# Attention over values with the values held stationary on two halves of the array

**Profiler page.** How to read it: one execution, slowest core, us unless ns; L and a number is a source line. 1 busy time by engine, 2 the same in 40 slices (tenths; PEclk the granted TensorE clock), 3 DMA queues, 4 the chain that set the end, 5 groups by cost and what they waited for, 6 DMA issues and landing times.

```text
span 1058.8 us, 13761 instructions
## 1 busy us (share of the span) xinstructions
PE 978.1 (92%) x4688; PEld 536.9 (51%) x4688; DVE 583.6 (55%) x1178; ACT 260.0 (25%) x583; POOL 274.7 (26%) x402
## 2 busy tenths in 40 slices
PE   3789999999987989999999999879999999999994
PEld 0344555555455655666777677455333344444331
DVE  1455555555566556557676666673644444444542
ACT  1232222222242222223232332103111111111210
POOL 4122222222240111011011000302444425444253
PEclk9789999999999889999999999879999999999997
DMA  9794443443153322112121101697889999999891
GB/s 314 284 407 171 152 152 143 152 152 118 54 183 73 115 88 78 72 70 96 35 90 40 51 20 41 282 387 257 339 335 356 365 413 370 367 363 350 333 336 53
DMA packets 69373, 213.35 MB, mean 202 GB/s; under 512 B 24747, under 2 KB 28478, under 8 KB 53942
## 3 DMA queue, kind: packets, MB, share of 16 engines
q1 hardware_dynamic: 46336, 181.82, 45.9%
q0 software_dynamic: 19440, 26.79, 7.4%
q10 hardware_dynamic: 3526, 3.85, 1.1%
HBM read 190.22 MB, written 65.97 MB: 242 GB/s over the span
## 4 chain that ended last, share of the span: by engine, by line
PE 62%; DMA 17%; DVE 9%; issue 5%; POOL 5%; ACT 1%; ACTq 1%; SPq 0%; DVEq 0%; POOLq 0%
PE bank L1173 14%; PE bank L1345 11%; DMA residual_scratch<-acc,ids 9%; PE bank L1126 8%; PE bank L1552 6%; PE bank L1287 6%; PE bank L1315 5%; PE bank L1578 3%; DMA xg<-ffn_input_scratch,ids 3%; PE bank L1254 2%; DMA out<-acc,ids 2%; PE bank L1138 2%; PE bank L1154 2%; DMA grope<-in_g_knorm 1%; PE bank L1184 1%
## 5 line engine op out<-in xcount | busy, mean ns | idle before, releaser
L1552 PE MATMUL bank<-WGU,xT 128*32 128x512 f32 (+2 forms) x832 | 190.5, 594 | 1.5 <-DVE xT L2596 1.1
L1173 PE MATMUL bank<-W_in,hT 128*128 128x512 f32 (+3 forms) x480 | 172.9, 543 | 3.3 <-DMA W_in<-in_w_in 3.3
L940 POOL TENSOR_SCALAR st<-st 128x1 f32<-128x1 f32 (+5 forms) x76 | 17.6, 231 | 504.2 <-DVEq L1930 219.0
L1173 PEld LDWEIGHTS bank<-W_in,hT 128*128 128x128 f32 (+1 forms) x480 | 80.1, 185 | 91.3 <-issue 84.5
L1552 PEld LDWEIGHTS bank<-WGU,xT 128*32 128x32 f32 (+2 forms) x832 | 69.7, 139 | 103.0 <-issue 103.0
L1345 PE MATMUL bank<-W_out,mT 128*128 128x512 f32 (+1 forms) x288 | 115.4, 564 | 0.1
L1578 PE MATMUL bank<-WD,hidT 128*32 128x512 f32 (+2 forms) x416 | 99.5, 604 | 2.7 <-DVE hidT L2612 2.7
L1315 PEld LDWEIGHTS bank<-vall,probT 128*128 128x128 f32 x616 | 76.9, 192 | 15.7 <-issue 14.6
L1287 PE MATMUL bank<-kT,qT 104*128 104x512 f32 (+5 forms) x224 | 80.3, 497 | 0.7 <-ACTq L1799 0.6
L2372 DVE COPY probT<-bank 128x512 f32<-128x512 f32 (+3 forms) x92 | 50.8, 552 | 54.6 <-PE bank L1126 47.7
L1315 PE MATMUL bank<-vall,probT 128*128 128x64 f32 (+1 forms) x616 | 78.9, 273 | 0.0
(11 more groups left out here) (316 smaller groups left out, 1309.7 us busy)
## 6 DMA issues: line engine op xcount, KB each, us to landing
WGU<-in_w_gate_e SPq DMA_DIRECT2D x32, 1024.0 KB, 9.2
WGU<-in_w_up_e SPq DMA_DIRECT2D x32, 1024.0 KB, 12.7
WD<-in_w_down_e SPq DMA_DIRECT2D x32, 1024.0 KB, 7.9
ada_w<-in_w_ada SPq DMA_DIRECT2D x24, 1024.0 KB, 7.7
kbuf<-k_scratch SPq DMA_DIRECT2D x12, 384.0 KB, 5.1
xbuf<-in_x_prompt SPq DMA_DIRECT2D x8, 512.0 KB, 3.7
W_in<-in_w_in SPq DMA_DIRECT2D x2, 2048.0 KB, 19.3
W_out<-in_w_out SPq DMA_DIRECT2D x1, 4096.0 KB, 20.6
```

Of the source, the lines that this page charges most:

```text
L1173: ins = mm(out, hT[:, place_of[t] % 2, k, :R], W_in[:, k, c0 + c.start:c0 + c.stop], start=(k == 0), stop=(k == KD - 1))
L1552: ins = mm(out[c:c + n], xT[:, k, c:c + n], WGU[LOADS.index(x) % SLOTS][:, :, k, :], start=(k == 0), stop=(k == KD - 1))
```

**Old kernel.**

| what | value |
|---|---|
| median of 3 runs | 1063.41 us |
| profiled execution, its own time | 1060.52 us |
| its span | 1058.8 us |
| PE busy | 978.1 us, 92% |
| DVE busy | 583.6 us, 55% |
| ACT busy | 260.0 us, 25% |
| POOL busy | 274.7 us, 26% |
| mean granted TensorE clock | 0.965 of full speed |

**Task.**

```python
def chunk_causal_attend(q, q_pos, k, v, k_pos):
    s = jnp.einsum("bqhd,bkhd->bhqk", q.astype(jnp.float32), k.astype(jnp.float32)) * (QK_DIM ** -0.5)
    mask = (k_pos[None, :] // CHUNK) <= (q_pos[:, None] // CHUNK)
    s = jnp.where(mask[None, None], s, -jnp.inf)
    p = jax.nn.softmax(s, axis=-1)
    return jnp.einsum("bhqk,bkhd->bqhd", p, v.astype(jnp.float32)).astype(v.dtype)
...
    att = mla_attend(q, q_pos, k, v, k_pos).reshape(B, S, ATT_WIDTH)
...
    merged = jnp.concatenate([rms_norm(att, lw["g_out_attn"]), rms_norm(gm, lw["g_out_gmlp"])], axis=-1)
    return merged @ lw["w_out"], ckv_new, krope_new, v_rows
```

**Patch.** From prompt tile 3 on (step group 4, since the sample is 0), `O` makes the value block the stationary operand and the turned probabilities the moving one. Even key blocks accumulate in partitions 0 to 63 of the bank, odd ones in partitions 64 to 127, so the bank holds two partial sums of the attention turned, 64 value columns by 128 queries, for four heads at a time. After heads 0 to 3 and after heads 4 to 7 ScalarE copies the bank to `oT`, TensorE multiplies `oT` with `both` (two 64x64 identities above one another), which turns it back and adds the halves, and VectorE divides by the row sums from a ring bank. The scaling of the rows moves from step 1 to step 2 of the next tile.

```diff
+    both = sb("both", [P, VD])
+    oT = sb("oT", [P, 4, P])
...
+    FIRST_TURNED = 4
+
+    def values_held(s):
+
+        return s >= FIRST_TURNED
...
+        if values_held(s) and h == 5:
+            work += [("attention", s, 0)]
+        if s and values_held(s - 1) and h == 1:
+            work += [("attention", s - 1, 1)]
...
-    closing = [("W_out", LAST - 1, 4), ("W_out", LAST - 1, 5), ("mT", LAST, 0), ("W_out", LAST - 1, 6), ("W_out", LAST, 0)]
+    closing = [("W_out", LAST - 1, 4), ("attention", LAST, 1), ("W_out", LAST - 1, 5), ("mT", LAST, 0), ("W_out", LAST - 1, 6), ("W_out", LAST, 0)]
...
             if h == 0 and s:
-                pe.wait_ge(s_Ofree, s)
+                pe.wait_ge(s_Ofree, min(s, FIRST_TURNED))
+            if values_held(s):
+                if h % 4 == 0 and 2 * (s - FIRST_TURNED) + h // 4:
+                    pe.wait_ge(s_oT, 2 * (s - FIRST_TURNED) + h // 4)
+                for b, r in bl:
+                    j = b % 2
+                    ins = mm(psum[7][j * VD:(j + 1) * VD, (h % 4) * P:(h % 4 + 1) * P], vall[:, b, h * VD:(h + 1) * VD], probT[:, u % 2, b],
+                             start=(b < 2), stop=(b + 2 >= len(bl)))
+                if h == 3:
+                    ins.then_inc(s_half, 1)
             wide = len(heads_of(t, h)) * VD
-            for b, r in bl:
+            for b, r in [] if values_held(s) else bl:
                 ins = mm(psum[7][:, h * wide:(h + 1) * wide], probT[:r, u % 2, b], vall[:r, slot0(t) + b, h * wide:(h + 1) * wide],
                          start=(b == 0), stop=(b == len(bl) - 1))
...
+        def attention(s, half):
+
+            pe.wait_ge(s_oT, 2 * (s - FIRST_TURNED) + half + 1)
+            ps = b2.claim(pe, ("attn", seq[s], half))
+            for j in range(4):
+                ins = mm(ps[:, j * VD:(j + 1) * VD], oT[:, j], both[:], start=True, stop=True)
+            b2.full(ins, ("attn", seq[s], half))
...
+        def attention_copied(s, half):
+
+            if half:
+                act.wait_ge(s_heads, s + 1)
+                b2.read(act, ("attn", seq[s], 0))
+            else:
+                act.wait_ge(s_half, s - FIRST_TURNED + 1)
+                if s > FIRST_TURNED:
+                    b2.read(act, ("attn", seq[s - 1], 1))
+            A(oT[:], psum[7][:].rearrange("p (h n) -> p h n", n=P), ACT.Copy).then_inc(s_oT, 1)
+
         prep(0)
         for s, h in STEPS:
             exps(s, h)
+            if values_held(s) and h == 5:
+                attention_copied(s, 0)
+            if s and values_held(s - 1) and h == 1:
+                attention_copied(s - 1, 1)
...
+        attention_copied(LAST, 1)
         router_exponentials(1, 0, EARLY)
         turned("mT1", LAST)
...
+        def attention_half(s, half):
+
+            c, n = sums(s) + 4 * half, slice(half * GW // 2, (half + 1) * GW // 2)
+            tag = ("attn", seq[s], half)
+            if nkeys(seq[s]) > 512:
+                do(V.tensor_tensor(st2[:, c:c + 4], st2[:, c:c + 4], st2[:, c + 8:c + 12], ALU.add))
+            do(V.reciprocal(st2[:, c:c + 4], st2[:, c:c + 4]))
+            ps = b2.read(dve, tag)
+            last_read(V.tensor_tensor(attn[:, n].rearrange("p (h n) -> p h n", n=VD), ps[:, 0:GW // 2].rearrange("p (h n) -> p h n", n=VD),
+                                      bcast(st2[:, c:c + 4].unsqueeze(2), [P, H // 2, VD]), ALU.mult), tag, b2)
+            if half:
+                do(V.tensor_tensor_reduce(junk_v2[:], attn[:], attn[:], 1.0 / GW, 0.0, ALU.mult, ALU.add, st2[:, 42:43]))
+                signal(s_ms)
...
-            if s and h == 0:
+            if s and h == 0 and not values_held(s - 1):
                 attention_rows(s - 1)
-            if s and h == 1:
+            if s and h == (2 if values_held(s - 1) else 1):
                 attention_scale(s - 1)
+            if s == 3 and h == 0:
+                do(V.tensor_tensor(both[:], ident[:, 0:VD], ident[:, VD:P], ALU.add))
...
-        attention_rows(LAST)
+        attention_half(LAST, 1)
         attention_scale(LAST)
```

More of the change, by code:

```diff
@@ L288, in build_in @@
     route_base = cursor[0]
+    cursor[0] = gate_base + 5 * D
+    both = sb("both", [P, VD])
+    cursor[0] = route_base - 4 * (512 + 24)
+    oT = sb("oT", [P, 4, P])
+    cursor[0] = route_base
     TT9 = NT + 1
@@ L527, in build_in @@
     s_heads = sem("tile_heads_done")
+    s_half = sem("first_half_of_heads_done")
+    s_oT = sem("turned_attention_copied")
     s_fold = sem("attend_constants_then_router_weights_then_expert_order_then_early_bases_ready")
@@ L623, in uses @@
             return [("rb", 1)]
+        if work == "attention":
+            return [(("attn", t, part), 1)]
         if work == "rankA":
@@ L1474, in _ @@
                    "W_out": out_, "h2T": lambda s, i: h2T_(s), "router": lambda s, i: router(s), "fold": lambda s, i: fold(),
-                   "x2T": x2T_, "x2router": x2_router, "rankA": lambda s, i: rankA(), "rankB": lambda s, i: rankB()}
+                   "attention": attention, "x2T": x2T_, "x2router": x2_router, "rankA": lambda s, i: rankA(), "rankB": lambda s, i: rankB()}
         freed(4)
@@ L2434, in work @@
                 fold()
+            if name == "attention":
+                attention_half(of, part)
             if name == "rankA":
```

**Outcome.** Run time went up by 0.91%.

The changed kernel takes 1072.81 us (median of 8 runs, 1068.04 to 1076.13) where the kernel before takes 1062.80 us (8 runs, 1057.68 to 1068.48). The ratio is 1.0091, with a 95% interval of 1.0067 to 1.0115: about 9.7 us slower. The profiled execution took 1074.67 us, its span is 1072.8 us. The forecast was 1057 us with a range of 1049 to 1067 us.

What follows compares the result with a forecast made beforehand. The prediction took TensorE to bound the kernel in the attention stage. It summed -18 us saved, +8.6 us for turning back and +3 us of waits to about -6.5 us, and predicted 1057 us, range 1049 to 1067 us.

Steps and rivals of the forecast that it cites:

- 18 us saved by the halves: Products with the values, prompt tiles 3 to 7: 480 passes, some 52 us, fall to 34 us on two overlapping halves.
- 8.6 us of products: Turning back adds 8 products per tile, 80 passes of the old shape at 0.11 us each.
- 2 to 4 us of waits: The new ScalarE copy ahead of awaited work, and the last tile's chain at the end, together cost this much.
- TensorE bounds the stage, so what it issues less shows nearly in full: Middle of the attention stage: TensorE is busy 59.2 of 60 us at full clock, so fewer passes there save time.
- VectorE's free quarter of the time: In the middle of the attention stage, VectorE was said to have a quarter of its time free.
- a chain with little beside it: At the end, the last tile's copy, products and product with the sums; part of the 2 to 4 us.
- The way to the other side: Halves overlap little: nothing saved, 8.6 us and some 6 us of waits remain, about 1078 us; slower by over 1% 0.10.

**Why the prediction was wrong.**

The main cause of the measured outcome: turning the attention back costs more than holding the values on halves saves. With the turning back alone, on the old products, the kernel takes 1.0122 times the time before (1.0088 to 1.0156), about 13 us more; with the halves alone, without the turning back, 0.9926 times (0.9899 to 0.9953), about 8 us less; with both 1.0091 times, about 9.7 us more. In one stretch of the profiles, from the turning of tile 3's queries to the last tile's merged rows (245.1 us before), they add up to within half a microsecond: +14.7 us and -7.4 us against +7.6 us for the change.

The forecast was 6.5 us less: 18 us saved by the halves, 8.6 us of products and 2 to 4 us of waits paid for the turning back. The step that failed is the first: the 18 us, and that they show nearly in full. They came to 12.0 us of TensorE's work and 7.4 us of time, which is 10.6 of the 14 us between the forecast and the stretch. The cost of turning back, 14.7 us where 11.6 was forecast, is 3.1 us more of it.

- **TensorE bounds the stage, so what it issues less shows nearly in full.** This half of the failed step is worth 4.6 us. It was read from an average, 59.2 of 60 us busy, and VectorE's free quarter of the time was taken for a reserve at every place. In the changed kernel TensorE works 1.3 us less in the stretch and the stretch is 7.6 us longer; its idle time rose from 4.4 to 13.3 us. Once a tile, two steps after its last product, VectorE and ScalarE work off a queue that starts when a piece of the output projection ends. In the kernel before, TensorE got there almost as that queue ended (0.4 us of idle time or less in the later tiles), so the reserve was next to nothing. There the changed kernel waits. In the timelines of the last tile's step, the kernel before, then the changed one:

```profile
627.58 1.89 PE L1315 MATMUL bank<-vall,probT 128*128 128x64 f32 x16
...
630.19 1.90 PE L1315 MATMUL bank<-vall,probT 128*128 128x64 f32 x16
...
632.49 1.06 PE L1126 MATMUL bank<-ident,merged 128*128 128x128 f32 x8 [0.40 <-DVE probT L2372]
```

```profile
633.13 1.09 PE L1336 MATMUL bank<-probT,vall 128*64 128x128 f32 x16
633.33 0.69 DVE L2210 TENSOR_TENSOR tmp<-bank,bc_next 128x512 f32<-128x512 f32 x1
...
634.17 1.22 DVE L2214 TENSOR_TENSOR x_att<-x_att,tmp 128x1024 f32<-128x1024 f32 x1
...
635.18 1.09 PE L1336 MATMUL bank<-probT,vall 128*64 128x128 f32 x16
...
635.54 0.49 DVE L2474 TENSOR_SCALAR merged<-attn,st 128x512 f32<-128x512 f32 x1
...
637.76 0.69 DVE L2423 COPY probT<-bank 128x512 f32<-128x512 f32 x1
...
638.60 1.94 PE L1144 MATMUL bank<-ident,merged 128*128 128x128 f32 x8 [2.33 <-DVE probT L2423]
```

  The two products with the values in it, 16 passes each, gained 0.7 us each, and both gains are spent as waiting; the scaling (0.49 us), which the turning back pushed from step 1 to step 2, lengthens the queue on top. From the first of these products, which starts where the piece of the output projection ends, to the turning of the merged rows it is 4.91 us before and 4.80 us with the halves alone, 5.56 us with the turning back alone and 5.47 us with both: the form of the products hardly enters, the later scaling does. With the halves alone the extra idle time in the stretch was 4.6 us, more than a third of what they had gained. Turning the merged rows one step later moved the wait from one engine's result to another's (7.3 us before the move, 4.4 and 3.0 us after) and gave a ratio of 1.0080 beside 1.0085. No run gave VectorE less to do at this place, so what the halves would give without the wait isn't shown.

  The Trainium skill, page "TensorEngine Tiling (Array Packing)", section "PSUM Bottleneck", says that a faster TensorE doesn't speed up emptying PSUM, which can then set the pace. The trace agrees in part: it is VectorE's copy out of the bank (0.69 us) that ends the 2.33 us wait, but most of the queue ahead of it is other work.

- **The products with the values go from 52 to 34 us, 18 us saved.** The size of the passes was right; the saving of 18 us was not, and this half of the failed step is worth 6.0 us. From the start of a head's products to the next instruction the timelines give 0.84, 1.07, 1.29, 1.51 and 1.73 us for 4 to 8 key blocks before, and 0.59, 0.80, 0.81, 1.02 and 1.03 us after; times 8 heads that is 51.5 and 34.0 us. What was left out is the way in and out: from the last output projection to the first pass with the values 1.72 us became 1.81, and the turning of the probabilities behind them went from 0.88 to 0.93 us. Some 0.14 us at each of 40 heads is 5.6 us, and TensorE's work fell by 12.0 us, not 18, with the halves alone. With the idle time above 7.4 us remained in the stretch, and 0.9926 of the time.

  The Trainium skill, page "TensorEngine Tiling (Array Packing)", section "When to Use Tiling", advises this very exchange, the swap of stationary and moving with two column tiles, where the moving side has 64 columns. The passes bear it out (1.73 to 1.03 us for 8 blocks); what undoes it here is what surrounds them.

- **The turning costs 8.6 us of products and 2 to 4 us of waits.** Mis-sized: with the turning back alone TensorE works 10.3 us more in the stretch and is idle 4.4 us more, 14.7 us where the forecast had 10.6 to 12.6. The work is 1.03 us for each of the 10 halves of tiles, 8 passes each, where the forecast had 0.86. Of the waits, 1.4 us are ahead of the first half in four of the five tiles, 0.36 us each, behind ScalarE's copy of the turned queries; some 1.9 us are ahead of the merged rows, behind the later scaling. At the end of the stage it is as forecast, a chain with little beside it: the last rows' wait grew from 0.45 to 1.64 us, with the turning back alone and with both.

- **The way to the other side.** The forecast gave slower by over 1% a chance of 0.10, by halves that overlap little. They overlap fully: two products of 128 moving columns, four passes, take about 0.21 us as a pair, where the transposes, with as many moving columns on the whole array, take 0.44 us for four passes, and the odd block of 5 or 7 costs as much as a pair. The loss came another way, by the cost per tile of what surrounds them. The measured ratio, 1.0091, lies within 1%, to which the forecast gave 0.68, but as a loss and not as the gain that its sum has, so it doesn't bear the mechanism out. The gain grows with the key blocks and the cost doesn't: with the change only in the tiles of 7 and 8 blocks the kernel takes 0.9997 times the time before (0.9970 to 1.0025), so leaving the tiles of 4 to 6 blocks alone removes the loss. But even there nothing is won.

- **What stays open.** The stretch accounts for 7.6 of the 9.7 us. Two profiles of the changed kernel put the rest of the span, from the first gate and up passes on, at 343.8 and 337.8 us, against 336.9 us before and 346.1 us with the halves alone, a kernel whose median time is the lowest. That part varies from one execution to the next by more than the 2 us that are missing, so the rest is not attributed. The clock has a share in it: the first 32 gate and up passes took 9.56 and 8.89 us in the two profiles of the changed kernel, at a mean granted clock of 0.78 and 0.81 in a window of 20 us around them, against 7.09 us at 0.93 before. The kernels changed from tile 3 on all have it (8.79 to 9.56 us in five profiles) and the one changed from tile 6 on has not (7.09 us), but with one profile of most of them it isn't shown that the change causes it.

**What to carry to other kernels.**

A busy share of 99% doesn't say that another engine is far behind: look, step by step, at how long the other engines' queues have been done when the busy one comes for them; where that is under the time to be saved, the saving turns into a wait. Price a new layout with what it takes to get back out of it, per unit of work, and compare that with the gain of the smallest and of the largest unit: here some 3 us a tile against 0.5 us between tiles of 4 and 5 key blocks and 2.3 us between tiles of 6 and 7. If an undo is needed, run it alone and the new form alone before both are built together.

**What the runs showed of the hardware.**

The change of form itself has a price that neither form shows inside: entering the passes on halves after passes on the whole array took 0.09 us more than between passes of the whole array, and the transposes behind them 0.05 us more.

A wait of 2.33 us in the last tile was followed by a lower granted clock, in the changed kernel (0.89 of full speed on average from 632 to 648 us), in its second profile and in the variant that changes only tiles 6 and 7, which has the same wait (0.89 on average over 16 us in each of them); the level is either 2.4 or 1.2 GHz. The 8 transposes behind the wait took 1.94 us and the four score passes 2.66 us where they take 1.06 and 1.88 us, 1.7 us in all. Where the wait there was 0.40 us (before), 1.06 us (turning back alone), 1.53 us (rows turned a step later) or 1.67 us (halves alone) the clock held. With the halves alone a wait of 1.96 us ahead of the last tile's merged rows was followed by four output projection passes in 3.19 us, where they take 1.88 us; in the same place 1.64 us in the changed kernel was not. The Trainium skill, page "TensorE: Matmul & The Clock Gate", section "What's actually happening", has the clock depend on how busy the engine was of late, which these rows agree with.
